# First blocks of the odd mixer: states staged contiguously, constants in columns the MLP has left, waits on single steps

## What was changed

Most constants of the mixer now lie in columns that the MLP has used for its transposed rows (hTm), which are free after its last W1 matmul, and the first rows (xno0) lie in those of W1. Their loads wait for that matmul alone. The states are loaded as contiguous rows into a tile of their own (cst) and copied by GpSimd into the convolution tile; on the way out they are copied into another (cso) and stored from there. Waits for the MLP's last eviction become waits for the single steps that each tile needs, each PSUM bank has its own wait for its last use in the MLP, and the mixer's place in the programs' order moves from 1520 to 1466.

```diff
--- before.py
+++ after.py
@@ -50,7 +50,7 @@
     "dve_conv": "cx cv", "dve_ln": "bns mv vc", "dve_gmlp": "ma ym", "dve_scan": "gt bb hm0 hb0 hz0 hs yr",
     "pool_rstd": "rse rs rsem rsm rsoe rso", "pool_rstd2": "fse fr lne lnr", "pool_windows": "s1 s2 s3 s4", "pool_bonus": "bv bvb",
     "pool_gn": "gre gr og8", "pool_wkv": "rt a kt rk", "pool_shift": "df dx", "pool_odd": "vg vn om1 ecl hl",
-    "pool_edge": "t3l ld ld1 ec armz psh",
+    "pool_edge": "t3l ld ld1 ec armz psh", "pool_conv_edge": "ecs cso",
 }
 STEP_SEM = {step: stage for stage, steps in STAGE.items() for step in steps.split()}
 
@@ -318,8 +318,8 @@
         self.wx = new("wx", 512)
         self.wa = new("wa", 512)
         self.bs = new("bs", 8)
-        self.ho = new("ho", 512, BF16)
-        self.hTo = [new("hTo%d" % k, 1024, BF16) for k in range(2)]
+        self.HLs = new("HLs", 64)
+        assert c[0] <= self.col_of["act"]
         self.gg = [new("gg%d" % k, 1024) for k in range(2)]
         o = c[0]
         self.EC = new("EC", 1036)
@@ -327,17 +327,28 @@
         self.ug = new("ug", 1024)
         self.vg = new("vg", 1024)
         self.xc = new("xc", 1024)
-        self.tx = new("tx", 1024)
         self.ta = new("ta", 1024)
         self.sq = new("sq", 1024)
+        assert c[0] <= self.col_of["xn0"]
+        c[0] = self.col_of["xn0"]
+        hTo0 = new("hTo0", 1024, BF16)
+        self.ho = new("ho", 512, BF16)
+        o = c[0]
+        yTo1 = new("yTo1", 512, BF16)
+        self.cst = at("cst", o, 192)
+        assert c[0] <= self.col_of["xr0"]
+        c[0] = self.col_of["xr0"]
+        self.hTo = [hTo0, new("hTo1", 1024, BF16)]
+        o = c[0]
+        self.tx = new("tx", 1024)
+        self.cso = at("cso", o + 768, 192)
         self.hh = new("hh", 1024)
-        self.yTo = [new("yTo%d" % k, 512, BF16) for k in range(2)]
+        self.yTo = [new("yTo0", 512, BF16), yTo1]
         self.yro = [new("yro%d" % k, 512, BF16) for k in range(2)]
         self.ytm = new("ytm", 256, BF16)
         o = c[0]
         self.mt = new("mt", 512)
         self.junko = at("junko", o, 512, BF16)
-        self.HLs = new("HLs", 64)
         self.HLp = new("HLp", 8)
         self.h0 = new("h0", 64)
         assert c[0] <= self.pers0, c[0]
@@ -425,7 +436,7 @@
         self.m = Mem(nc)
         self.ps = [nc.alloc_psum_tensor("ps%d" % b, [128, 512], F32) for b in range(8)]
         self.ra = Ring((0, 1))
-        self.ro = Ring(range(8))
+        self.ro = Ring((3, 0, 1, 2, 6, 7, 4, 5))
         self.rb = Ring(range(2, 8))
 
     def bk(self, name, *key):
@@ -1554,7 +1565,7 @@
 
 
 TM = (1000.0, 1800.0)
-TO = 1520.0
+TO = 1466.0
 MB = ((0, 4, 128), (512, 4, 128), (2048, 1, 64), (1024, 4, 128), (1536, 4, 128))
 
 
@@ -1687,6 +1698,7 @@
         q.wait_ge("xo", NT - 1, 1)
     else:
         q.wait_ge("xoo", NT - 1, 1)
+        q.wait_ge("o_lru_s")
 
 
 def tile_rows(u):
@@ -1905,6 +1917,9 @@
 def pe_o(q, K, b):
     m, e, i, n = K.m, q.e, b.i, b.n
     hT = m.hTo[i % 2]
+    if i == 0:
+        K.ro.back.update({3: ("hTm", (0, NT - 1)), 4: ("xra", (0, NT - 1, 0)), 5: ("xra", (0, NT - 1, 1)), 6: ("xra", (0, NT - 2, 0)),
+                          7: ("xra", (0, NT - 2, 1)), 0: ("relu", (0, 159)), 1: ("relu", (0, 157)), 2: ("relu", (0, 158))})
     for t in range(b.nt):
         u = b.u0 + t
         yield b.t0 - 6 + t
@@ -1990,7 +2005,7 @@
         u = b.u0 + t
         yield b.t0 - 9 + t
         if u == 0:
-            q.wait_ge("xra", 0, NT - 1, 1)
+            q.wait_ge("act", 0, 159)
         q.wait_ge("xno%d" % (u % 2), u)
         if i > 1:
             q.wait_ge("ym", OB[i - 2].u0 + OB[i - 2].nt - 1)
@@ -2006,6 +2021,10 @@
         q.wait_ge("tro", u)
         if i > 1:
             q.wait_ge("pu", OB[i - 2].u0 + OB[i - 2].nt - 1)
+        if i == 0:
+            q.wait_ge("hm", 0, NT - 1)
+        if i == 1:
+            q.wait_ge("xst0", 0, NT - 1)
         out = m.hTo[i % 2][:, :].rearrange("p (k c) -> p k c", c=256)[:, :, t * 128:t * 128 + b.tn]
         src = K.bk("tro", u)[:, :].bitcast(BF16)[:, 0:8 * b.tn].rearrange("p (k c) -> p k c", c=b.tn)
         q.then_inc(e.activation(out, src, AF.Copy), "hTo", u)
@@ -2049,6 +2068,10 @@
             q.wait_ge("prep")
             if i > 0:
                 q.wait_ge("hs", i - 1)
+            if i == 0:
+                q.wait_ge("xst1", 0, NT - 2)
+            if i == 1:
+                q.wait_ge("o_conv_s")
             for c in range(2):
                 k = 2 * pr + c
                 ins = e.activation(dst[:, k * n:(k + 1) * n], K.bk(z, i, pr)[:, c * n:(c + 1) * n], AF.Tanh,
@@ -2090,11 +2113,21 @@
         if u > 1:
             q.wait_ge("ho", u - 2)
         rstd_pool(q, K, SS + u % 2, RSE + u % 2, RS + u % 2, b.tn, 1024e-6, "rso", "rsoe", (u,))
+    if i == 0:
+        yield b.t0 - 2.5
+        q.wait_ge("w2p", 0, NT - 1, 1)
+        q.wait_ge("cst")
+        cst = m.cst[:, :].rearrange("p (k s w) -> p k s w", s=16, w=3)
+        q.then_inc(e.tensor_copy(ec[:, :, :, 0:3], cst), "ecs")
     if i == 1:
         yield b.t0 - 2.5
-        q.wait_ge("o_conv_s")
         q.wait_ge("cv", 0, 3)
-        q.wait_ge("xra", 0, NT - 1, 1)
+        q.wait_ge("exr", 0, 0)
+        q.wait_ge("exr", 0, 1)
+        q.wait_ge("xst1", 0, NT - 2)
+        cso = m.cso[:, :].rearrange("p (k s w) -> p k s w", s=16, w=3)
+        q.then_inc(e.tensor_copy(cso, ecv(K, OB[0])[:, :, :, 4:7]), "cso")
+        q.wait_ge("cso")
         q.then_inc(e.memset(ec[:, :, :, 0:3], 0.0), "ecl", 1)
         q.then_inc(e.memset(m.HLp[:, :], 0.0), "hl", 0)
     for t in range(b.nt):
@@ -2135,6 +2168,8 @@
         q.wait_ge("go")
         if u > 0:
             q.wait_ge("tro", u - 1)
+        else:
+            q.wait_ge("hm", 0, NT - 1)
         ins = e.scalar_tensor_tensor(m.ho[0:b.tn, :], m.xno[u % 2][0:b.tn, :], K.smc(RS + u % 2, 1, 0, b.tn), m.g32o[0:b.tn, :], ALU.mult, ALU.mult)
         q.then_inc(ins, "ho", u)
     for k in range(4):
@@ -2237,19 +2271,23 @@
 def sp_o(q, K, b):
     m, e, i, dr = K.m, q.e, b.i, K.dr
     if i == 0:
-        yield b.t0 - 30
-        q.wait_ge("xra", 0, NT - 1, 1)
-        q.wait_ge("xst0", 0, NT - 1)
-        q.wait_ge("xst1", 0, NT - 2)
+        yield b.t0 - 55
+        q.wait_ge("w1p", 0, 159)
+        q.then_inc_dma(e.dma_start(out=m.xno[0][0:b.tn, :], in_=dr["xm2"][b.row:b.row + b.tn, :]), "xno0", 0)
         for nm, t in (("g_o", m.g32o), ("lng", m.lng), ("lnb", m.lnb), ("wmT", m.wm), ("wmS", m.wms), ("wmk", m.wmk),
                       ("wx_bd", m.wx), ("wa_bd", m.wa), ("bs", m.bs)):
             q.then_inc_dma(e.dma_start(out=t[:, :], in_=dr[nm]), "c3")
-        q.then_inc_dma(e.dma_start(out=ecv(K, b)[:, :, :, 0:3], in_=dr["st_conv"].rearrange("p (k s w) -> p k s w", s=16, w=3)), "ecs")
+        q.wait_ge("hm", 0, NT - 1)
+        q.then_inc_dma(e.dma_start(out=m.cst[:, :], in_=dr["st_conv"]), "cst")
         q.then_inc_dma(e.dma_start(out=m.HLs[:, :], in_=dr["st_lru"]), "st_lru")
     for t in range(b.nt):
         u = b.u0 + t
+        if i == 0:
+            break
         yield b.t0 - 14 + t
         r = b.row + 128 * t
+        if i == 1 and t == 0:
+            q.wait_ge("w1p", 0, 159)
         if u > 1:
             q.wait_ge("ho", u - 2)
         q.then_inc_dma(e.dma_start(out=m.xno[u % 2][0:b.tn, :], in_=dr["xm2"][r:r + b.tn, :]), "xno%d" % (u % 2), u)
@@ -2257,9 +2295,8 @@
         yield b.t0 + 14
         q.wait_ge("vn", 0)
         q.then_inc_dma(e.dma_start(out=dr["o_gv_s"], in_=m.vg[0:64, 0:512]), "o_gv_s")
-        q.wait_ge("exr", 0, 0)
-        q.wait_ge("exr", 0, 1)
-        q.then_inc_dma(e.dma_start(out=dr["o_conv_s"].rearrange("p (k s w) -> p k s w", s=16, w=3), in_=ecv(K, b)[:, :, :, 4:7]), "o_conv_s")
+        q.wait_ge("cso")
+        q.then_inc_dma(e.dma_start(out=dr["o_conv_s"], in_=m.cso[:, :]), "o_conv_s")
     if i == NOB - 1:
         yield b.t0 + 19
         q.wait_ge("exr", i, 0)
```

## The program it belongs to

```python
x = x + jnp.square(jax.nn.relu(hf @ ff_w1[0])) @ ff_w2[0]    # the first MLP ends
h = rmsnorm(x, od_norm_g)
q = h @ od_w_in                                               # 1024 -> 2048
# gMLP half
z = gelu(q[..., :1024]); u, v = z[..., :512], z[..., 512:]
v = layernorm(v) * ln_g + ln_b
yC = u * (tril(ws) @ v + bs)                                  # per chunk of 128 and head
# RG-LRU half
full = concatenate([conv_buf, xr], 1)                         # 3 carried rows ahead
xc = sum(full[:, j:j + T] * conv_w[j] for j in range(4)) + conv_b
gx, ga = sigmoid(xc @ wx + bx), sigmoid(xc @ wa + ba)         # 8 blocks of 64
a = exp(-8 * ga * softplus(-lam)); b = sqrt(1 - a * a) * gx * xc
yD = scan(h = a * h + b) * gelu(gate_in)
x = x + concatenate([yC, yD], -1) @ od_w_out
# also returned: full[:, -3:] (the new convolution state) and the last h
```

## The kernel as it stood

| | before |
|---|---|
| time, median of 3 runs | 3044.13 us (3026.09 to 3286.7) |
| profiled execution, its own time | 3030.99 us |
| its span, slowest core (all cores) | 3029.5 us (2996.5 to 3029.5) |
| granted TensorE clock, mean of the cores | 0.866 to 0.876 |
| busy share PE, DVE, ACT, POOL | 80%, 38%, 29%, 35% |
| PE busy in 2050 to 2100 us | 0.00 of 50 us |
| PE busy in 2125 to 2175 us | 15.53 of 50 us |
| PE busy in 2175 to 2400 us | 188.52 of 225 us |
| states in (ECs<-st_conv), 96 KB, issue to landing | 47.3 us |
| states out (o_conv_s<-ECs), 96 KB, issue to landing | 55.5 us |

### Its profile

The page is one execution under the profiler, slowest core; times in us unless marked ns, Lnnn a source line. Parts: engine busy times, 40 slices in busy tenths (PEclk is TensorE's granted clock), DMA queues, the critical chain, the costliest instruction groups (busy, mean ns, idle before and its releaser), DMA issues.

```text
span 3029.5 us, 78474 instructions; the slowest of 8 cores (2996.5 to 3029.5 us)
## 1 busy us (share of the span) xinstructions
PE 2414.4 (80%) x32568; PEld 1663.9 (55%) x32568; DVE 1154.6 (38%) x1715; ACT 875.4 (29%) x1770; POOL 1053.1 (35%) x1253
## 2 busy tenths in 40 slices
PE   1878888888888888878479989981388846998998
PEld 1757777777777777767334444431255523444444
DVE  1355666666666666653201010001266630201111
ACT  1222333333333333232122222201255523222321
POOL 2354444444444444441131324310133213242431
PEclk7778889889899889787689999995688877998999
DMA  9212000000000000040292020177923263101111
GB/s 131 58 74 48 24 24 24 24 24 24 24 24 24 24 24 24 9 79 17 58 176 73 23 82 22 49 153 136 24 81 96 91 134 81 64 24 67 45 50 49
DMA packets 68412, 172.60 MB, mean 57 GB/s; under 512 B 31520, under 2 KB 33184, under 8 KB 62432
## 3 DMA queue, kind: packets, MB, share of 16 engines
q1 hardware_dynamic: 61584, 119.87, 16.8%
q0 software_dynamic: 6480, 47.71, 9.5%
HBM read 176.62 MB, written 38.65 MB: 71 GB/s over the span
## 4 chain that ended last, share of the span: by engine, by line
PE 64%; DVE 10%; issue 10%; DMA 5%; SPq 4%; POOL 2%; ACT 2%; another core or an unknown queue 2%; DVEq 0%; ACTq 0%; POOLq 0%
PE ps L1608 15%; PE ps L1621 14%; PE ps L1037 10%; PE ps L487 5%; DMA xn<-xm 2%; PE ps L1468 2%; PE ps L1198 2%; PE ps L1175 2%; SPq L2307 2%; SPq L2248 1%; DVE G L1115 1%; PE ps L1267 1%; DVE xc L2150 1%; DMA xm<-xro 1%
## 5 line engine op out<-in xcount | busy, mean ns | idle before, releaser
L1621 PE MATMUL ps<-w,act 128*128 128x512 bf16 (+1 forms) x2176 | 483.4, 383 | 0.0
L1608 PE MATMUL ps<-hTm,w 128*128 128x512 bf16 (+1 forms) x2560 | 470.3, 346 | 6.9 <-ACT hTm L1681 2.8
L1733 POOL TENSOR_TENSOR act<-rt 128x512 bf16<-128x512 f32 (+1 forms) x320 | 287.6, 901 | 301.5 <-ACT rt L1655 299.8
L1608 PEld LDWEIGHTS ps<-hTm,w 128*128 128x128 bf16 x2560 | 221.4, 99 | 255.0 <-issue 15.8
L1621 PEld LDWEIGHTS ps<-w,act 128*128 128x128 bf16 (+1 forms) x2176 | 214.8, 100 | 254.3 <-issue 7.8
L1655 ACT ACTIVATE rt<-ps 128x512 f32<-128x512 f32 (+1 forms) x320 | 167.1, 523 | 419.6 <-PE ps L1608 391.7
L1790 DVE SCALAR_TENSOR_TENSOR hm<-xn,sm,gff 128x1024 bf16<-128x1024 f32 (+1 forms) x34 | 43.6, 1282 | 493.9 <-POOL sm L1742 493.8
L1740 POOL TENSOR_SCALAR sm<-sm 128x1 f32<-128x1 f32 (+1 forms) x85 | 18.8, 221 | 528.4 <-ACT junkm L1673 214.2
L1807 DVE TENSOR_TENSOR xr<-ps,xr 128x512 f32<-128x512 f32 (+1 forms) x68 | 43.8, 685 | 405.6 <-PE ps L1621 373.2
L487 PE MATMUL ps<-hT,w_in 128*128 128x128 bf16 (+1 forms) x2992 | 185.6, 223 | 11.4 <-DMA w_in<-w_in_e 7.4
L487 PEld LDWEIGHTS ps<-hT,w_in 128*128 128x128 bf16 x2992 | 171.7, 101 | 22.7 <-issue 17.8
(11 more groups left out here) (274 smaller groups left out, 4898.4 us busy)
## 6 DMA issues: line engine op xcount, KB each, us to landing
w<-ff_w POOLq DMA_DIRECT2D x32, 1024.0 KB, 30.5
xn<-xm SPq DMA_DIRECT2D x32, 512.0 KB, 5.6
xr<-xm SPq DMA_DIRECT2D x32, 512.0 KB, 4.5
xm<-xd SPq DMA_DIRECT2D x33, 256.0 KB, 3.4
xa<-xe SPq DMA_DIRECT2D x16, 512.0 KB, 5.1
xd<-xe SPq DMA_DIRECT2D x16, 512.0 KB, 4.7
xm<-xr SPq DMA_DIRECT2D x16, 512.0 KB, 2.9
xno<-xm SPq DMA_DIRECT2D x16, 512.0 KB, 7.5
```

Of the source, the lines that this page charges most:

```text
L1608: ins = e.matmul(K.ps[bank][:, 0:n], m.W1[l][:, o:o + 128], hT[:, k * 512:k * 512 + n], start=k == 0, stop=k == 7)
L1621: ins = e.matmul(K.ps[banks[hh]][0:b.n, :], m.act[:, f * 512 + x * 128:f * 512 + x * 128 + b.n], m.W2[l][:, f * 1024 + hh * 512:f * 1024 + ...
L1733: q.then_inc(e.tensor_tensor(m.act[:, f * 512:f * 512 + b.cols], rt, rt, ALU.mult), "act", l, k3)
```

## A guess before measuring

Transfers were taken to bound the stretch around the change, with TensorE waiting. The second block's eviction at about 2060 instead of 2176.48 us saves 116 us, less about 8: 3030 - 108 = 2922 us, range 2892 to 2955.

## On the chip

The kernel now needs 2.5% less time.

The change made the kernel faster: the ratio of its time to that of the kernel before is 0.9745, with a 95% interval of 0.971 to 0.9781. The profiled execution took 2955.96 us where the one before took 3030.99 us. The median of all six runs, 3095.14 us, is above that of before (3033.29 us) because in four of them the cores of one or both dies ran at a lower granted clock, and the ratio and all that follows leave those out. The two that remain took 2949.44 and 2955.96 us.

A forecast was written before the change was run, and what follows sets the result against it.

The forecast's parts named there:

- two holes: TensorE idle between first MLP and mixer's second block's first eviction; removing both was to save 116 us, before 8 taken back.
- second hole: Mixer's second block: edge columns wait for the states' store, GpSimd waiting 50.7 us; first eviction only at 2176.48 us.
- I take back about 8 us: MLP's residual rows queue behind 2 MB of constants, following blocks' rows share the queue with weights: about 8 us lost.
- A second term: Mixer's second block: rows asked for at about 2032 us land 14.17 us later; first eviction at about 2060 us.
- first hole: Before the mixer's first projection: late constants, then states blocking the queue 40.11 us; projection to start some 75 us earlier.
- strongest rival: MLP's last two tiles stall, next blocks' rows come late: some 60 us or more back, about 2980 us; no separate chance.
- kept its pace: Behind the mixer's second block: everything keeps its pace, so the kernel takes 3030 - 108 = 2922 us.

## Looking back

### Why the prediction was right about the gain and wrong about its size

Forecast were 2922 us, 108 us less than the profiled execution before, by removing two holes of idle time between the first MLP and the mixer's second block. The comparison gives a ratio of 0.9745, and the two compared executions took 2949.44 and 2955.96 us. The direction was right, and the gain came where it was expected. It is 75 us in the profiled execution, 33 us short of the 108; of the two executions one lies just inside the stated range of 2892 to 2955 us and one just outside.

**The main cause of the measured gain** is the removal of these two holes. From the end of the MLP's last W2 product to the second block's first eviction took 144.9 us before and 38.2 us after, in the median of the cores. With the contiguous states alone it took 93.4 us and the kernel 0.9812 of its time before; so about 51.5 us of it are the contiguous states. On the slowest cores, where it is 49.7 us, 45.2 us of them are the second hole, that is the store of 8192 runs of 12 bytes, on which the second block's edge columns had waited 50.7 us. The other 55.2 us are the constants and first rows loaded under the MLP together with the waits on single steps; no run separates these two.

**The main cause of the shortfall** is the term "I take back about 8 us", which was to cover both the residual rows of the MLP's last tiles, late behind the constants, and late rows of the next blocks. The first alone measured 24.4 us on the slowest cores (W2 product 55.4 us before, 79.84 us after), and 21.7 us in the median. The prediction counted the constants as 2 MB more in the same queue ahead of the rows. It missed that SyncE works in order, and that the new group begins with a wait for the last W1 matmul: the load of the first tile's residual rows, issued at 1921.80 us before, stood behind that wait and went out at 1985.99 us. VectorE had the rows at 2027.88 us, and TensorE stood idle for 21.93 us. By an estimate of mine the wait and the constants were both needed for it. In the kernel before, the second tile's rows were asked for about as late (1990.86 us), but with no constants ahead, and took 21.5 us to land where this one took 41.7 us; by that, without the constants the first tile's rows would have landed at about 2007.5 us (1985.99 + 21.5), just as TensorE came to a stop at 2007.4 us, and the stall would have been some 1.5 us. With this one load put ahead of the group again the product took 67.5 us in the median, and with the constants behind the second row too, and the second MLP's weights late, 62.5 us. TensorE then also started slowly: the windows of the kernel after, over the product before the stall, the stall, the first matmuls behind it and the rest, with the length, the busy times (and instructions) of PE, PEld (TensorE's weight loads), DVE, ACT and POOL, the granted clock, the DMA share and GB/s:

```profile
1979.60:2007.40 27.80, 27.79 (x129) 12.41 (x127) 0.00 (x0) 3.63 (x7) 4.91 (x9) 1.00 0.92 182
2007.40:2029.30 21.90, 0.00 (x0) 0.02 (x1) 1.29 (x2) 0.00 (x0) 0.00 (x0) 0.62 0.84 192
2029.30:2033.30 4.00, 3.98 (x10) 1.47 (x11) 0.00 (x0) 0.00 (x0) 0.00 (x0) 0.52 0.77 261
2033.30:2057.00 23.70, 23.70 (x112) 10.65 (x109) 5.30 (x8) 0.00 (x0) 0.00 (x0) 1.00 0.25 90
```

Behind the idle time the granted clock was 0.52, near the 1.2 GHz level, and ten matmuls took 3.98 us; at 1.00 they took 0.215 us each (27.79 over 129). That is about 1.8 us on top of the stall.

**A second term was too small:** the second block's rows were to land 14.17 us after their issue, like the MLP's last store, and its eviction was to come 29.4 us after the last matmul (2031.0 to 2060.4 us). It came after 40.1 us on the slowest core, 10.7 us later. The reference was one tile; the block needs two, which share the queue with 8 MB of weights and were squared 19.2 and 27.6 us after their issue. A smaller part is the eviction itself, put at about 2 us behind the start of the projection; it came 3.7 us behind it (2095.82 to 2099.54 us). With these weights asked for later the stretch took 23.8 us on every core, and the kernel 0.9641 of its time before.

**Right in its result, wrong in its reason,** was the first hole. The prediction said that the states' 12-byte runs block the queue for 40.11 us ahead of the first block. With the states contiguous and all else as before, SyncE stuck for 36.26 us on the next load instead, the constants still landed at 2095.69 us, and the block started only 4.5 us earlier behind the MLP's end. What made the first hole is that constants and rows were asked for only when the second MLP's weights were already loading; no run moves that request alone, but in the changed kernel, where they are asked for under the MLP, the first projection starts as the last W2 matmul ends. As the change moves both, the error didn't show in its sum. For the second hole the reason was right.

**The sum of the slowest cores** closes: the product 24.4 us longer, the stretch to the second block's eviction 105.7 us shorter (145.8 to 40.1), the rest of the mixer 1.2 us longer, the second MLP 0.6 us longer, and the start of the product 4.4 us later (1975.2 to 1979.6; the cores of one execution differ there by 22 to 24 us, so this is not the change's): 105.7 - 24.4 - 1.2 - 0.6 - 4.4 = 75.1 us, the difference of the spans. Of the 33 us that are missing from the forecast, 27.1 are the two terms (24.4 and 10.7, less the 8 taken back), 4.4 the later start, which no step could foresee, and 1.8 the rest of the mixer and the second MLP. So everything behind the second block kept its pace within 1.8 us, as forecast.

**The strongest rival** of the prediction, that stalls in the MLP's last tiles and late rows of the next blocks give back some 60 us, named both mechanisms that took place. Against the forecast of 29.4 us and an unchanged product they took 10.7 and 24.4 us, together 35.1 us, and not 60: the direction held, with 75 us of gain left.

### What to carry to other kernels

When loads are pulled forward in a queue that one engine issues in order, look at what their wait pushes back, not only at the bytes. A prefetch that stood behind them in the program now waits for their condition. Size a load that will run beside another stream from a row where as many transfers shared the queue, and hold bulk weights that are needed much later until the small rows on the path have been asked for. Loads that are moved back again have to be checked for what then waits for them: 8.12 us of TensorE on one core here. Carry few-byte runs through a contiguous tile and a copy in SBUF, which took 0.37 us here, above all where something waits for the store.

### What the runs showed of the hardware

A store of 96 KB in 8192 runs of 12 bytes took 55.5 us from issue to landing, with hardly any other traffic (2 GB/s in the stretch). As contiguous rows it took 1.6 us with only the states staged contiguously, and 11.1 us beside the weights. The Trainium skill, page "DMA: Bandwidth & Descriptors", section "Specifications", sets the smallest transfer for line rate at 512 B; the traces agree in kind: runs of 12 bytes, 55.5 us, against rows of 768 bytes, 1.6 us.

A transfer in SyncE's queue isn't spared by GpSimd's. While GpSimd's queue moved 6 MB of projection weights, the residual rows of one tile (512 KB) in SyncE's queue took 21.5 us from issue to landing, and 41.7 us with 2 MB ahead of them. GpSimd's own transfers hardly felt those 2 MB: the last of the projection weights, 2 MB, landed after 42.4 us before and 42.2 us after the change. The stretch ran at 182 to 192 GB/s with the DMA engines 84 to 92% busy. The Trainium skill, same page, section "Issuing engines are not separate DMA queues", says that transfers from different engines interleave on the same 16 DMA engines, and the trace agrees.

Issuing can itself block. A transfer usually holds SyncE for 0.3 to 0.7 us. Some held it far longer, each behind 2 to 3 MB asked for in its own queue, while GpSimd's weights of 6 to 8 MB were under way: 40.11 us for 32 KB of states in the kernel before, 36.26 us for three loads of rows with only the states staged contiguously, and 11.99 us for 4 KB of constants (bs) where the constants stood behind both residual rows. The load that is held is not the one that is large, and every store behind it waits too. In the changed kernel, whose constants are asked for as GpSimd's weights only begin, the twelve loads of that group held SyncE for 0.38 to 0.67 us each on the slowest core, and at most 4.3 us on any. That a queue is full when SyncE is held is my inference; no trace shows how full it is.
